# Last modulation row computed in the tail, slot maps without GpSimd, first gathers before the barrier

### What is the reference?

```python
ada = (silu(c) @ w_ada + b_ada)                       # 9 rows (1 prompt, 8 samples) x 6*1024
shift1, scale1, gate1, shift2, scale2, gate2 = split(ada, 6)
h = rmsnorm(x, g_mix) * (1 + scale1) + shift1
... # projections, two attention mixers, sigmoid gates, merge
x = x + gate1 * (merged @ w_out)
h2 = rmsnorm(x, g_moe) * (1 + scale2) + shift2
x = x + gate2 * hier_moe(h2)   # 4 groups x 4 experts: top-1 group, top-2 experts, SwiGLU, hidden 256
y = rmsnorm(x, g_final)
```

### Which lines change?

The row gate2 leaves `project`. `pre` keeps a copy of the activated conditioning vectors (`cT`, in the place that later holds the slot tables), and `tail` computes the row as plain fp32 products: four loads of 1 MB into the place of the spent merge output once all w_out products are done, products for k = 0 ahead of the last transposes, k = 1 to 3 ahead of the prefix products, k = 4 to 7 and the bias behind them, a copy on ScalarE, and a store. VectorE makes the share maps, ScalarE the row map; the product of the maps is split in two (token columns, share columns). The first four gathers are issued in `tail` as soon as the tokens are known. The first expert's up weights are split into high and low in quarters.

```diff
 # pre
+                            dve.tensor_copy(cT, c_cols)
 # project
-  [x for c in range(KD) for x in (("g", 2 * c), ("g", 2 * c + 1), ("a", 2 + c // 2, c % 2))])
+  [x for c in range(KD) for x in ((("g", 2 * c), ("g", 2 * c + 1)) + ((("a", 2 + c // 2, c % 2),) if c < 6 else ()))])
 # First
+            def gather(self, pool, n, tok, h2_d):
+                pool.indirect_dma_start(self.hg[n % 4], None, h2_d, ...(ap=tok[:, n:n + 1], axis=0)).then_inc(self.hg_in[n % 4], 16)
 # tail, SyncE
+                    def load_gate():
+                        sp.wait_ge(prod_done, TT)
+                        wa_v = w_ada[0].rearrange("(k p) n -> p k n", p=P)
+                        for c in range(4):
+                            sp.dma_start(gate_w[:, 2 * c:2 * c + 2, :], wa_v[:, 2 * c:2 * c + 2, 5 * D:6 * D]).then_inc(gate_w_in[c], 16)
+                        sp.dma_start(gate_b, b_ada[:, 5 * D:6 * D]).then_inc(gate_b_in, 16)
                     for t in range(TT):
+                        if t == TT - 1:
+                            load_gate()
                         sp.wait_ge(x1_ready, t + 1)
...
-                    sp.wait_ge(prod_done, TT)
                     sp.wait_ge(tiles_known, 1)
...
                         first.load_down(sp, n, expert[n], side[n], new)
+                    sp.wait_ge(gate_taken, 1)
+                    sp.dma_start(ada_d[5], gate_row).then_inc(gate_out, 16)
+                    sp.wait_ge(gate_out, 16)
 # tail, GpSimd
-                    pool.wait_ge(tile_onehot, 1)
-                    for c in range(3):
-                        pool.tensor_tensor(to[:, :, 3 + c, :], to[:, :, 0, :], wp[:, c, :]..., ALU.mult).then_inc(w_onehot, 1)
+                    pool.wait_ge(prod_done, TT)
+                    for j in range(2):
+                        pool.wait_ge(h2_out[j], 16 * ((TT + 1 - j) // 2))
+                    pool.wait_ge(tokens_known, 1)
+                    for n in range(4):
+                        first.gather(pool, n, token, h2_d)
 # tail, TensorE
+                    def gate(k):
+                        if k == 0:
+                            pe.wait_ge(gated, TT - 1)
+                        if k % 2 == 0:
+                            pe.wait_ge(gate_w_in[k // 2], 16)
+                        for half in range(2):
+                            pe.matmul(G[0:NR, 2 + half, :], cT[:, k, :], gate_w[:, k, half * 512:(half + 1) * 512], start=k == 0, stop=False)
...
+                        if t == TT:
+                            gate(0)
                         if 1 <= t <= TT:
                             turn(t - 1)
                         if t >= 2:
                             logit(t - 2)
+                    for k in range(1, 4):
+                        gate(k)
                     pe.wait_ge(consts, 13)
                     pe.wait_ge(m_ready, 1)
                     pe.matmul(TB[:, 1, 0:TT * NE], tri[:], ...)
                     pe.matmul(TB[:, 1, 256:256 + TT * NE], ones[:], ...).then_inc(prefix, 1)
+                    for k in range(4, KD):
+                        gate(k)
+                    gate_bias()
                     pe.wait_ge(onehot, 1)
+                    pe.wait_ge(row_onehot, 1)
+                    one_hot(0, 0).then_inc(counted, 1)
                     pe.wait_ge(w_onehot, 3)
-                    for i in range(2 * TT):
-                        m = pe.matmul(TB[:, 0, 0:NCOL * SLOT_TILES], at[:, i, :], to[:, i, :, :]..., start=i == 0, stop=i == 2 * TT - 1)
-                    m.then_inc(counted, 1)
+                    one_hot(1, 3).then_inc(shared, 1)
 # tail, ScalarE
+                    act.wait_ge(tile_onehot, 1)
+                    act.activation(to[:, :, 2, :], to[:, :, 0, :], ACT.Copy, scale=row_id[:, 0:1]).then_inc(row_onehot, 1)
+                    act.wait_ge(gate_done, 1)
+                    act.activation(gate_row..., G[0:NR, 2:4, :], ACT.Copy).then_inc(gate_taken, 1)
 # tail, VectorE
-                    do(dve.tensor_scalar(to[:, :, 2, :], to[:, :, 0, :], row_id[:, 0:1], None, ALU.mult))
                     dve.tensor_tensor(at[:], ..., ALU.is_equal).then_inc(onehot, 1)
+                    dve.wait_ge(w_split, 1)
+                    for c in range(3):
+                        dve.tensor_tensor(to[:, :, 3 + c, :], to[:, :, 0, :], wp[:, c, :]..., ALU.mult).then_inc(w_onehot, 1)
                     dve.wait_ge(counted, 1)
...
+                    dve.scalar_tensor_tensor(token, col(0, 1), float(P), te[:], ALU.mult, ALU.add).then_inc(tokens_known, 1)
...
+                    dve.wait_ge(shared, 1)
+                    do(dve.tensor_copy(share, col(1, 2)))
 # experts
+                def pieces(n):
+                    return [slice(0, QK), slice(QK, HK)] if n == 0 else [slice(0, HK)]
...
-                    for n in range(4):
-                        gather(n)
```

More of the change, by code:

```diff
@@ L96, in program @@
         vecT = sb("vecT", [P, 2 * KD])
+        slots = sb("slots", [P, 3 * SLOT_TILES])
+        cT = slots[:, 0:KD * (NB + 1)].rearrange("p (k n) -> p k n", n=NB + 1)
         G = top.enter_context(nc.psum_tensor("G", [P, 6, 512], F32))
@@ L690, in _ @@
                     for j in range(2):
-                        sp.wait_ge(a_out[j], 16 * KD // 2)
+                        sp.wait_ge(a_out[j], 16 * 3)
                     for j in range(2):
@@ L1368, in __init__ @@
                 self.hg = [flat[:, (12 + j) * D:(13 + j) * D] for j in range(4)]
-                self.taken = [nc.alloc_semaphore(f"first_{n}") for n in ("u00", "u01", "u10", "u11", "d0", "d1")]
-                self.u_in, self.d_in = (self.taken[0:2], self.taken[2:4]), self.taken[4:6]
+                self.taken = [nc.alloc_semaphore(f"first_{n}") for n in ("u00", "u01", "u10", "u11", "d0", "d1", "g0", "g1", "g2", "g3")]
+                self.u_in, self.d_in, self.hg_in = (self.taken[0:2], self.taken[2:4]), self.taken[4:6], self.taken[6:10]
                 self.w1v, self.w3v = (w[0].rearrange("e (k p) n -> p e k n", p=P) for w in (w1, w3))
                 self.w2v = w2[0].rearrange("e (k p) n -> p e k n", p=P)
+            def gather(self, pool, n, tok, h2_d):
+                pool.indirect_dma_start(self.hg[n % 4], None, h2_d, bass.IndirectOffsetOnAxis(ap=tok[:, n:n + 1], axis=0)).then_inc(self.hg_in[n % 4], 16)
             def raw_up(self, side, c):
@@ L1388, in load_down, with stage_tail @@
                   .then_inc(self.d_in[n % 2], 16)
-        def stage_tail(mhi, mlo, raw, tile_expert, tile_side, token, dest, share, whi, wlo, staged, first):
+        def stage_tail(mhi, mlo, gate_w, gate_b, gate_row, raw, tile_expert, tile_side, token, dest, share, whi, wlo, staged, first):
             ctx = ExitStack()
@@ L1448, in stage_tail @@
                 weights_known, tile_onehot, w_step, w_onehot = sem("weights_known"), sem("tile_onehot"), sem("w_step"), sem("w_onehot")
+                gate_w_in, gate_b_in = [sem(f"gate_w_in{c}") for c in range(4)], sem("gate_b_in")
+                gate_done, gate_taken, gate_out = sem("gate_done"), sem("gate_taken"), sem("gate_out")
+                row_onehot, w_split, shared, tokens_known = sem("row_onehot"), sem("w_split"), sem("shared"), sem("tokens_known")
                 block = ctx.enter_context(nc.Block())
@@ L1452, in stage_tail @@
                 late = lambda t: t // (TT - 1)
+                NR = NB + 1
                 rows_of = {r: (mod[:, r - 2, :], raw[r - 2][:].rearrange("p k n -> p (k n)")) for r in (2, 3, 4)}
@@ L1546, in _ @@
                     part.then_wait(pool, pool.tensor_tensor(w_rest[:, 1, :], w_rest[:, 0, :], wp[:, 1, :], ALU.subtract))
-                    part.then_wait(pool, pool.tensor_copy(wp[:, 2, :], w_rest[:, 1, :]))
-                    pool.wait_ge(tile_onehot, 1)
-                    for c in range(3):
-                        pool.tensor_tensor(to[:, :, 3 + c, :], to[:, :, 0, :], wp[:, c, :].unsqueeze(2).to_broadcast([P, 2 * TT, SLOT_TILES]),
-                                           ALU.mult).then_inc(w_onehot, 1)
+                    pool.tensor_copy(wp[:, 2, :], w_rest[:, 1, :]).then_inc(w_split, 1)
+                    pool.wait_ge(prod_done, TT)
[4 more added lines that the diff above has]
+                        first.gather(pool, n, token, h2_d)
                 @block.tensor
@@ L1582, in logit, with gate_bias, one_hot @@
                         m.then_inc(logits, 1)
+                    def gate(k):
[5 more added lines that the diff above has]
+                            pe.matmul(G[0:NR, 2 + half, :], cT[:, k, :], gate_w[:, k, half * 512:(half + 1) * 512], start=k == 0, stop=False)
+                    def gate_bias():
+                        pe.wait_ge(gate_b_in, 16)
+                        for half in range(2):
+                            m = pe.matmul(G[0:NR, 2 + half, :], ones[0:1, 0:NR], gate_b[:, half * 512:(half + 1) * 512], start=False, stop=True)
+                        m.then_inc(gate_done, 1)
+                    def one_hot(bank, c):
```

(72 more changed lines are left out.)

### What does the profiler show before the change?

One profiled execution on the slowest core, in us unless ns is written; L12 is line 12 of the kernel. 1 busy time (PEld: TensorE's weight loads), 2 busy tenths in 40 slices (PEclk: granted clock), 3 DMA queues, 4 the chain that ended last, 5 costly groups with the idle time before them and its releaser, 6 DMA issues. The chain is left out here.

```text
span 1677.2 us, 23870 instructions
## 1 busy us (share of the span) xinstructions
PE 1505.5 (90%) x8837; PEld 1339.7 (80%) x8837; DVE 932.4 (56%) x1173; ACT 778.5 (46%) x1109; POOL 181.5 (11%) x131
## 2 busy tenths in 40 slices
PE   5999999999999979999999989969955998999950
PEld 3689899999999969988889979958854876788840
DVE  7622012223333237777777735442246997999948
ACT  8622011223333327777777732121113876787833
POOL 0000000000000010000000002111103333334320
PEclk9999999999999989999999989989976999999985
DMA  8355444457566669775566233444316899999538
GB/s 295 91 155 179 130 132 148 140 175 222 184 208 206 201 181 231 184 189 137 139 153 153 72 101 123 154 145 159 113 50 208 260 337 287 274 278 285 104 52 324
DMA packets 233077, 300.14 MB, mean 179 GB/s; under 512 B 86441, under 2 KB 171537, under 8 KB 232954
## 3 DMA queue, kind: packets, MB, share of 16 engines
q1 hardware_dynamic: 223458, 264.01, 51.6%
q0 software_dynamic: 9504, 34.61, 8.6%
HBM read 264.23 MB, written 87.81 MB: 210 GB/s over the span
## 5 line engine op out<-in xcount | busy, mean ns | idle before, releaser
L745 PE MATMUL G<-hhi,proj_whi 128*128 128x384 f32 x768 | 178.6, 341 | 0.0
L745 PE MATMUL G<-hhi,proj_wlo 128*128 128x384 f32 x768 | 176.2, 337 | 0.0
L745 PE MATMUL G<-hlo,proj_whi 128*128 128x384 f32 x768 | 176.1, 337 | 0.0
L1977 DVE TENSOR_TENSOR experts_ulo<-plain,experts_uhi 128x2048 fp32r<-128x2048 f32 x66 | 150.8, 2286 | 18.1 <-ACT experts_uhi L1921 12.4
L1081 PE MATMUL G<-items_WT,items_vt 128*128 128x128 f32 x1152 | 150.4, 276 | 0.5 <-ACT items_WT L1134 0.2
L1921 ACT ACTIVATE experts_uhi<-plain 128x2048 fp32r x66 | 126.7, 1921 | 34.2 <-PEq L80 23.4
L1081 PEld LDWEIGHTS G<-items_WT,items_vt 128*128 128x128 f32 x1152 | 139.1, 192 | 2.4 <-ACT items_WT L1134 1.9
L745 PEld LDWEIGHTS G<-hhi,proj_whi 128*128 128x128 f32 x768 | 136.0, 188 | 2.7 <-DVE proj_wlo L825 2.3
L745 PEld LDWEIGHTS G<-hhi,proj_wlo 128*128 128x128 f32 x768 | 137.8, 188 | 0.0
L745 PEld LDWEIGHTS G<-hlo,proj_whi 128*128 128x128 f32 x768 | 137.7, 188 | 0.0
L1878 PE MATMUL G<-experts_uhi,experts_ghi 128*128 128x512 f32 x264 | 108.6, 411 | 9.1 <-DVE experts_glo L1981 8.7
(11 more groups left out here) (314 smaller groups left out, 3141.3 us busy)
## 6 DMA issues: line engine op xcount, KB each, us to landing
plain<-in_w_dram SPq DMA_DIRECT2D x132, 512.0 KB
plain<-in_w_dram SPq DMA_DIRECT2D x33, 1024.0 KB
proj_wraw<-in_w_ada_dram SPq DMA_DIRECT2D x32, 512.0 KB
proj_wraw<-in_w_in_dram SPq DMA_DIRECT2D x20, 512.0 KB
qkhi_d<-proj_ohi SPq DMA_DIRECT2D x16, 576.0 KB, 2.8
qklo_d<-proj_olo SPq DMA_DIRECT2D x16, 576.0 KB, 3.0
gate_d<-proj_full SPq DMA_DIRECT2D x16, 576.0 KB, 3.6
merge_sg<-gate_d SPq DMA_DIRECT2D x16, 576.0 KB, 6.6
```

The costliest lines, as they stand in the source:

```text
L745: m = pe.matmul(G[:, g + c, 0:CH], w[r][:, k, :], a[:, k, c * CH:(c + 1) * CH], start=k == 0 and q == 0, stop=k == KD - 1 and q == 2)
L1977: dve.tensor_tensor(half(ulo[j], c), raw_up(side[n], c), half(uhi[j], c).bitcast(F32), ALU.subtract).then_inc(u_lo, 1)
```

### How fast was the old version?

| What | us |
| --- | --- |
| median of 3 runs | 1678.64 (1678.54 to 1680.18) |
| profiled execution: its own time / its span | 1679.18 / 1677.2 |
| TensorE matmul busy, share of the span | 1505.5, 90% |
| VectorE / ScalarE / GpSimd busy | 932.4 / 778.5 / 181.5 |
| `project`: last modulation piece on TensorE | 608.6 to 612.6 |
| `tail`: last w_out product ends | 1227.8 |
| `tail`: VectorE from the logits to the last slot map | 1243.70 to 1270.34 |
| `tail`: GpSimd's three share maps | 1259.37 to 1265.76 |
| `tail`: map products on TensorE | 1265.91 to 1269.04 |
| `experts`: first gather on GpSimd, first weight split on ScalarE | 1272.39, 1272.42 |
| `experts`: fourth gather leaves GpSimd | 1278.49 |
| `experts`: first product on TensorE | 1281.16 |
| mean granted TensorE clock 1205 to 1225, 1235 to 1275, 1285 to 1305 | 1.00, 0.50, 1.00 |

### What was expected?

TensorE, then the last eviction and store, bound the projection; the chain of last logits, VectorE routing and barrier bound the tail. The sum was 1678.6 - 8.3 - 1.9 = 1668.4 us, range 1664 to 1675.

### Did it help?

Run time stayed within half a per cent, down by 0.25%.

| | before | after |
| --- | --- | --- |
| median, 8 runs each, us | 1678.59 | 1674.77 |
| ratio after/before, 95% interval | | 0.9975 [0.9964, 0.9985] |
| profiled execution: its own time / its span | 1679.18 / 1677.2 | 1673.81 / 1672.1 |

The account below looks back on a forecast made before the run.

Parts of the forecast that it names:

- The projection gains 8.3 us: Projection: without the removed row's pieces, 3.7 us go with the first and 4.6 us at the stage's end.
- the term of its end: Projection's end: last gate and cache stores land in about 3 us, ending the stage near 615.4 instead of 620.04.
- Products of the row in the tail keep TensorE fast: Tail, TensorE: fp32 products may hold the transposes 2 us but speed the logits; -2 us net, prefix some 0.5 us sooner.
- Tokens known 3 us sooner without GpSimd's multiplications: Tail, routing: tokens come 3 us sooner once GpSimd's multiplications are gone.
- Gathers before the barrier give back 1.5 us: Tail's end: four gathers, 6.1 us of GpSimd before, now end before the barrier, costing 1.5 us.
- First weights in quarters bring the first product 0.75 us sooner: Start of the experts: splitting the first weights in quarters starts the first product 0.75 us sooner.
- The sum: Whole kernel: 8.3 us from the projection and about 1.9 us from the tail, giving 1668.4 us.
- The price of the products: Tail, TensorE: each k of the fp32 row products takes 1.7 us at full clock, 3.4 us at half.
- The rival that came in part: Tail: half clock through fp32 products holds transposes 2 us, prefix 4, slot maps 7; about 1683 us; chance of slower 0.08.

### Why the time moved by 3.8 us and not by 10.2 us

The main cause of the missing gain is that GpSimd does not pass the end of the stage, and with it the barrier does not open, until the gathers issued ahead of it have landed their rows. With nothing else changed but the four gathers issued behind the barrier again, the kernel took 1667.49 us instead of 1674.77 us: they cost 7.3 us, where 1.5 us were forecast. Point by point:

**The projection gains 8.3 us: right in the sum, wrong in the term of its end.** Without the last modulation row's two pieces, and without the bias load, eviction and store that hung behind the last of them, the stage is 8.4 us shorter from its first product to the start of the next stage. The prediction put 3.7 us on the first piece and 4.6 us on the end, with the last store landing in about 3 us. That store took 4.8 us to land (4.5 in the kernel before), and from the end of its issue to the next stage the time shrank by 3.0 us (from 8.1 to 5.0). The last store came 5.4 us sooner instead of 3.7, which made up for the miss: that is luck. One pair of traces is also too little for tenths: two executions with the row in the projection took 507.0 and 504.5 us for this stretch, four without it 497.3 to 498.5, a gain of 6 to 10 us. With the row put back into the projection alone, the kernel took 1686.04 us, so the whole move is worth about 11 us; where all of it arises is not shown.

**Products of the row in the tail keep TensorE fast: right, a little smaller.** The prediction said that the first fp32 products would hold the last transposes, but make the logits run faster, for 2 us net, and bring the prefix (the two small products that count tokens) 0.5 us sooner. The last transposes and logits shrank from 8.6 us (1234.95 to 1243.57) to 5.6 us (1225.43 to 1231.05), at a mean granted clock of 0.75 instead of 0.50 in the logits; counted from the last product with w_out, the first operation on the logits came 1.2 us sooner. The next products of the row run from 1230.98 to 1238.55 and the prefix stands behind them, which took 0.9 us of that back. So counted from the last product with w_out VectorE had the prefix 23.0 us later, against 23.3 before: 0.3 us are left. With the row put back into the projection it was 23.3 us again.

**Tokens known 3 us sooner without GpSimd's multiplications: right, and more.** From the prefix to the tokens it took 18.6 us before and 14.0 us after, and to the last VectorE operation of the tail 19.2 and 15.9 us. The row map that went to ScalarE and the split of the map product belong to this change too; no run separates them. With the row put back into the projection, 14.1 us to the tokens remain, so the fp32 products have no part in it.

**Gathers before the barrier give back 1.5 us: this step failed.** It counted only the time in which GpSimd issues four gathers, 6.1 us in the kernel before, and put the time until their rows land at nothing. From the last VectorE operation to the first operation of ScalarE in the experts the kernel before took 2.1 us, the changed kernel 11.2 us.

It was not the issue: with one gather ahead of the barrier GpSimd had issued it at 1258.23, and went on only at 1263.12. It was not the store of the row, which waits behind 3 MB of weights: sent by ScalarE on another queue, it left the interval at 11.4 us and the time at 1675.06 us; and with no row in the tail at all it was 11.5 us. It was what was in flight: with one gather it was 5.4 us, with four 11.2 us. With none it was 3.7 us, and there the store came last: SyncE, which had waited for it, came to the end of the stage at 1257.0, 1.8 us after the last VectorE operation.

The instruction that holds the changed kernel is GpSimd's drain at the end of the stage, before it signals the barrier: it lasted 8.96 us with four gathers, until 1264.7, 4.6 us with one, and 0.29 us with none. From the end of the drain that ends last to the first operation of ScalarE in the experts it takes 1.8 to 1.9 us in each of these kernels. No instruction of the tail waits for a gather's semaphore; the first that does is TensorE's in the experts.

The number to count with was the 5.9 us from issue to landing in the DMA view, behind the last issue at 1258.53, plus 2 us of barrier: that makes 1266.4, and the experts started at 1266.58. The trace of the kernel before had such times already: its four gathers landed 4.4 to 7.3 us after their issue. The Trainium skill (Perfetto Trace Analysis, section "DMA Instruction — SWDGE (GPSIMD)") says that the reported end of such an instruction is when the last descriptor has been generated, not when the data has moved. The trace agrees: the fourth gather's bar ends at 1259.47, and its queue moves packets until about 1264. That a bar had ended was therefore no sign that the engine could pass the barrier.

**First weights in quarters bring the first product 0.75 us sooner: right in the changed kernel, but only there.** From the first split to the first product it took 8.74 us before and 7.94 us after. VectorE starts on the low parts 2.1 us behind the first split instead of 3.0. With the gathers behind the barrier it is 8.72 us again, because the token rows come last. Early rows with the weights in halves were not tried.

**The sum.** The terms given for the tail (2 us net for the fp32 products, 3 for the tokens, 1.5 given back, 0.75 for the quarters) come to a gain of 4.25 us, or 2.75 if only the 0.5 us at the prefix count of the first; the forecast used 1.9. With 7.3 us given back instead of 1.5, the 10.2 us would have been 4.4, near the measured 3.8; that it comes so near is partly luck, as this sum was off. The price of the products was forecast at 1.7 and 3.4 us for each of the eight steps; it was 1.76 and 3.52. The row it was taken from, 0.69 us for 144 columns, gives 4.9 us at half clock if it is scaled by columns.

**The rival that came in part:** that the clock would stay at half through the fp32 products. It did through the first two, which took 3.52 us together, and from 1231 to 1235.5 (0.50). Then it rose: eight products behind the prefix took 7.03 us, 0.88 us each, at a granted clock of 1.00 from 1240 to 1245. So the prefix was held for 0.9 us against the logits instead of 4, and the slot maps not at all.

A part of the gain is also lost behind the barrier, as the windows of the first two slot tiles show (us, busy time and count of each engine, PEclk, DMA share, GB/s), here of the changed kernel:

```profile
1275.00:1280.00 5.00, 5.00 (x13) 3.84 (x13) 1.66 (x1) 0.00 (x0) 0.00 (x0) 0.51 0.99 330
1280.00:1285.00 5.00, 4.09 (x23) 3.07 (x21) 1.17 (x3) 1.70 (x3) 0.94 (x1) 1.00 0.24 78
1285.00:1290.00 5.00, 3.97 (x11) 3.09 (x12) 4.32 (x4) 5.00 (x4) 0.00 (x0) 0.67 0.30 105
```

The granted clock falls to half a second time from about 1286.6 to 1290; before, it stayed full from 1284.5 on. The first expert's products began 6.6 us sooner than before, those of the second tile ended 4.3 us sooner (1297.58 and 1293.24). The same fall stands in the traces with the gathers behind the barrier (0.50 from 1280.3 to 1283.5) and with the row in the projection (0.50 from 1296 to 1298), so it needs neither of the two. No run isolates its cause, and it stays open.

### What carries over to other kernels?

An indirect gather that GpSimd issues just ahead of a stage's barrier is not hidden behind it: count it until it has landed (here 5.9 us from its issue), and issue it behind the barrier or so early that it lands before the other engines are done. To see which engine holds a barrier, look at the drains at the end of the stage: the one that ends last is the holder. An unused stretch of TensorE can take work from a stage that TensorE bounds, even at fp32's price (here the move gained about 11 us), and the work may raise the clock for what follows; put it where no short product of the critical chain stands behind it. When a gain shrinks, line up the two traces event by event: the place where the difference jumps (here from 14.9 to 5.8 us) is where to experiment.

### What did the runs show of the hardware?

GpSimd's drain at the end of a stage lasted until the gathers in flight had landed: with four of 0.5 MB until 5.2 us after the end of the last issue, with one until 3.2 us after it. The barrier itself, with its reset of semaphores and second barrier, took 1.8 to 1.9 us behind the last drain in all of these kernels. An fp32 product of 512 columns with 9 columns of weights took 0.88 us at full clock, where the fp32r product of 512 columns in the projection's modulation pieces came every 0.23 us: nearly four times the price. VectorE's map of 128 x 2304 bf16 took 3.42 us while GpSimd multiplied and 2.56 us while it did not; the 128 x 594 map in front of it took 0.78 us in both.
